# The second gmlp block of a step, moved behind the gate products of the first half tile

### What is the reference?

```python
z = h @ w_in
zu, zv, xr, gr = split(z)                     # 512 columns each
# gmlp, in chunks of 128 tokens
u = gelu(zu); v = layer_norm(gelu(zv), ln_v_g, ln_v_b)
y_g = u * (tril(w_s) @ v + b_s)               # per chunk and head
# recurrence
xc = causal_dwconv(xr)                        # 4 taps
r = sigmoid(xc @ w_a + b_a); i = sigmoid(xc @ w_x + b_x)     # block diagonal
a = exp(-8 * r * softplus(-lam)); b = sqrt(1 - a*a) * (i * xc)
h_t = a_t * h_(t-1) + b_t
y_r = gelu(gr) * h
y = concat(rms_norm(y_g), rms_norm(y_r)) @ w_out
```

### Which lines change?

In the eight steps, `g_uv(2 * j1 + 1)` on TensorE goes from its place ahead of the transposes and the spatial products to behind the gate products of the first half tile; its two gelus on ACT go behind the tanhs of that half tile; and the unit list, which gives out the bank pairs, has the block behind R and I of half 0. In the first part of the ACT program two casts of the step t = -1 change their place in the text only, as that step has no gmlp block.

```diff
--- before.py
+++ after.py
@@ -314,8 +314,10 @@
             if kv(t - 1) is not None:
                 lun.append(("K", kv(t - 1), 0))
             if j is not None:
-                lun += [("UV", 2 * j, 0), ("UV", 2 * j + 1, 0)]
+                lun.append(("UV", 2 * j, 0))
             lun += [("R", t + 1, 0), ("I", t + 1, 0)]
+            if j is not None:
+                lun.append(("UV", 2 * j + 1, 0))
             lun += [("R", t + 1, 1), ("I", t + 1, 1)]
             if i is not None:
                 lun.append(("Y", 0, i))
@@ -853,8 +855,6 @@
                     own_norm(t + 2)
                 if t == 1:
                     k_stat()
-                if j1 is not None:
-                    g_uv(2 * j1 + 1)
                 if t == N_PRE:
                     gates(t + 1, 0)
                 if t == 4:
@@ -873,6 +873,8 @@
                     e.wait_ge(c_wab, 32)
                 if t != N_PRE:
                     gates(t + 1, 0)
+                if j1 is not None:
+                    g_uv(2 * j1 + 1)
                 if N_PRE <= t < NS - 2:
                     own_norm(t + 2)
                 if t + 1 < N_PRE:
@@ -1329,15 +1331,16 @@
                         k_norm()
                     if t == 4:
                         g_rowsum()
-                    if j1 is not None:
-                        g_gelu(2 * j1)
-                        g_gelu(2 * j1 + 1)
-                    if j3 is not None:
-                        g_tev(j3)
                     if t == -1:
                         cast_x(2, 0)
                         cast_x(2, 1)
+                    if j1 is not None:
+                        g_gelu(2 * j1)
+                    if j3 is not None:
+                        g_tev(j3)
                     tanh(t + 1, 0)
+                    if j1 is not None:
+                        g_gelu(2 * j1 + 1)
                     if t == 0:
                         k_square()
                     cast(t + 1, 1)
```

### What does the profiler show before the change?

The page is one execution under the profiler, slowest core; times in us unless marked ns, Lnnn a source line. Parts: engine busy times, 40 slices in busy tenths (PEclk is TensorE's granted clock), DMA queues, the critical chain, the costliest instruction groups (busy, mean ns, idle before and its releaser), DMA issues.

```text
span 1198.7 us, 20639 instructions; the slowest of 8 cores (1187.6 to 1198.7 us)
## 1 busy us (share of the span) xinstructions
PE 1034.2 (86%) x7643; PEld 733.6 (61%) x7643; DVE 765.0 (64%) x1006; ACT 738.1 (62%) x1067; POOL 85.2 (7%) x130
## 2 busy tenths in 40 slices
PE   2665578888778776898899989999999999999996
PEld 1221233344333333487576668888888888888885
DVE  2899788999998999877567783343333434343432
ACT  3898799999998779876567764232333333242322
POOL 1000011221211110010010000000000000000000
PEclk9877788888988877999899999999999999999998
DMA  8565958636345575589689534010101010101000
GB/s 266 168 112 127 161 96 147 105 75 163 65 98 110 116 132 88 104 165 194 124 158 264 192 145 168 1 72 1 71 1 71 2 71 1 71 2 71 1 36 36
DMA packets 19074, 121.50 MB, mean 101 GB/s; under 512 B 2336, under 2 KB 2720, under 8 KB 11680
## 3 DMA queue, kind: packets, MB, share of 16 engines
q0 software_dynamic: 10944, 65.80, 29.9%
q1 hardware_dynamic: 8032, 54.39, 13.3%
HBM read 142.99 MB, written 42.99 MB: 155 GB/s over the span
## 4 chain that ended last, share of the span: by engine, by line
PE 60%; DVE 16%; issue 9%; ACT 9%; DMA 4%; DVEq 1%; ACTq 0%; SPq 0%; POOLq 0%
PE pmem L1077 13%; PE pmem L1059 13%; PE pmem L1062 13%; ACT mem L1101 8%; PE pmem L671 7%; DVE mem L1564 5%; DVE mem L1572 5%; DMA mem<-xs 3%; DVE mem L1646 3%; PE pmem L958 2%; PE pmem L937 2%; PE pmem L816 2%; PE pmem L774 2%; DVE mem L1568 1%; DVE mem L1858 1%
## 5 line engine op out<-in xcount | busy, mean ns | idle before, releaser
L1101 ACT ACTIVATE mem<-pmem 128x512 f32<-128x512 f32 (+5 forms) x242 | 162.2, 688 | 324.6 <-PE pmem L1062 189.6
L1101 ACT ACTIVATE mem<-mem 128x512 f32<-128x512 f32 (+9 forms) x326 | 319.0, 1027 | 44.2 <-DVE mem L1564 25.6
L1572 DVE SCALAR_TENSOR_TENSOR mem<-mem 128x512 f32<-128x512 f32 (+4 forms) x408 | 256.0, 693 | 35.3 <-ACT mem L1101 34.9
L1101 ACT ACTIVATE mem<-pmem,mem 128x256 f32<-128x256 f32 (+1 forms) x352 | 182.2, 589 | 60.3 <-DVE mem L1568 27.4
L671 PE MATMUL pmem<-mem 128*128 128x512 bf16 x640 | 181.5, 449 | 42.6 <-DVE mem L1564 42.5
L1564 DVE TENSOR_TENSOR mem<-mem,pmem 128x512 bf16<-128x512 f32 (+1 forms) x96 | 69.5, 730 | 191.4 <-ACT mem L1101 190.3
L1564 DVE TENSOR_TENSOR mem<-mem 128x1024 f32<-128x1024 f32 (+3 forms) x97 | 151.2, 1567 | 54.9 <-ACT mem L1101 43.4
L1059 PE MATMUL pmem<-mem 128*128 128x256 bf16 x1408 | 182.5, 273 | 0.0
L1062 PE MATMUL pmem<-mem 128*128 128x256 bf16 x1408 | 182.5, 273 | 0.0
L671 PEld LDWEIGHTS pmem<-mem 128*128 128x128 bf16 x640 | 71.0, 113 | 152.4 <-issue 106.7
L1077 PE MATMUL pmem<-mem 128*128 128x256 bf16 x1408 | 155.8, 273 | 0.0
(11 more groups left out here) (94 smaller groups left out, 751.4 us busy)
## 6 DMA issues: line engine op xcount, KB each, us to landing
mem<-h1d SPq DMA_DIRECT2D x14, 1024.0 KB, 6.0
mem<-xs POOLq DMA_DIRECT2D x13, 1024.0 KB, 9.0
h1d<-mem POOLq DMA_DIRECT2D x8, 1024.0 KB, 10.8
outp<-mem SPq DMA_DIRECT2D x16, 512.0 KB, 2.6
mem<-xs SPq DMA_DIRECT2D x6, 1024.0 KB, 21.1
mem<-w_uvg SPq DMA_DIRECT2D x3, 2048.0 KB, 12.7
h1d<-mem SPq DMA_DIRECT2D x6, 1024.0 KB, 4.5
mem<-wdb POOLq DMA_DIRECT2D x2, 2816.0 KB, 11.7
```

The lines of the kernel that those rows point to most:

```text
L1101: return e.activation(out=out, in_=in_, func=func, **kw)
L1572: return e.scalar_tensor_tensor(out=out, in0=a, scalar=s, in1=b, op0=op0, op1=op1)
```

### How long did it take before?

| | us |
|---|---|
| time before, median of 3 runs | 1199.1 |
| lowest and highest run | 1195.51, 1328.78 |
| profiled execution: its own time | 1200.27 |
| profiled execution: span of the slowest core | 1198.7 |
| busy in the span: PE, DVE, ACT, POOL | 1034.2, 765.0, 738.1, 85.2 |

### What was predicted before the run?

DVE was taken to set the pace, ACT close behind. Delays of 1.4 us on ACT and about 1.4 us on TensorE, side by side, against a faster projection, gave 1 us net over eight steps, 8 us: 1207 us, range 1194 to 1224.

### Faster or slower?

Run time went up by 2.3%.

| | before | after |
|---|---|---|
| median | 1199.36 us (4 runs) | 1227.03 us (4 runs, 1226.08 to 1227.76) |
| ratio to before, 95% interval | | 1.0234 (1.0219 to 1.0248): slower |
| profiled execution, own time and span | 1200.27 us, 1198.7 us | 1227.09 us, 1225.5 us |

A forecast was written before the change was run, and what follows sets the result against it.

The forecast's parts named there:

- DVE sets the pace of these steps, with ACT close behind.: Eight gmlp steps of about 31 us: in one, DVE busy 29.59 of 30.60 us, ACT 27.33, PE 25.67.
- DVE's weights, not the block, hold up the spatial products, so that TensorE only idles longer there: TensorE ahead of the spatial products: taking the block's 3.62 us away from there only makes it idle longer.
- the spatial products would come some 1.7 us forward in the steps with key and value products: Steps where TensorE is late: removing the block ahead of the spatial products brings them some 1.7 us forward.
- No table load is added.: ACT: no extra table load expected, since gelus and tanhs follow one load before the change.
- The block waits until ACT has emptied the pair of the first tanhs.: Second block behind the gate products: needs that pair, so starts at about 334.1 us, when the input projection started before.
- The block takes 3.62 us there, so ACT waits 2.6 us for it.: ACT, after four tanhs of 2.42 us beginning at 332.86, waits 2.6 us for the moved block.
- The two gelus that come later no longer fill ACT's time ahead of the tanhs, 1.2 us more.: ACT ahead of the tanhs: 1.2 us more wait, making ACT about 3.9 us later in all.
- The projection, at 5.30 us after an idle stretch, may take 3.6 us when the idle time is gone.: Next projection on TensorE: may shorten from 5.30 to 3.6 us, set against the two delays.
- The two delays, on ACT and on TensorE, run side by side and slack takes most of them: 1 us per step.: Each step: ACT's net 1.4 us and TensorE's about 1.4 us overlap; with the faster projection, 1 us net.
- the 1.4 us put down: TensorE: projection ends 3.6 us later, its evacuation has about 2 us of slack, about 1.4 us left.
- The strongest way to the slower side: ACT becomes the pacemaker, 31 us, 1230 us.: Nothing absorbs ACT's 3.9 us in each of eight steps: 31 us, 1230 us; chance of slower overall 0.11.

### Why was the prediction wrong?

The forecast was 1207 us, at most 1224; the change took the kernel from 1199.4 to 1227.0 us, 2.3% slower.

**The main cause** is that the change puts the second gmlp block, with all its time, into the ring that paces a step, that is, the chain of waits that leads from an engine's work back to the same work one step later: tanhs of half tile 0, block, input projection, gate products of half tile 1, their tanhs, ACT's work (in half of the steps then DVE's weights and the spatial products) back to the tanhs of half tile 0. Before, it stood ahead of spatial products that wait for DVE anyway. With half of the block's sum left out, the changed kernel gets 16.4 us faster (ratio to before 1.0097 instead of 1.0234) and the kernel before 1.1 us (0.9991).

Point by point:

- *DVE sets the pace of these steps, with ACT close behind.* Not so in the changed kernel: DVE's share of the chain that ended last falls from 16% to 11% and ACT's rises from 9% to 15%.
- *DVE's weights, not the block, hold up the spatial products, so that TensorE only idles longer there.* Right: the wait grew from 13.1 to 28.7 us between 150 and 440 us. That the spatial products would come some 1.7 us forward in the steps with key and value products brought no time that the runs show: in the kernel before, second blocks 1.7 us shorter were worth 1.1 us in all.
- *No table load is added.* Right: 67 before and after. The Trainium skill (ScalarE: Activation LUTs, section "Table sets: the hidden batching unit") has functions loaded as named sets, so that only a change of set costs a load; the trace agrees, with the gelus, the copy and the tanhs behind one load of 1.28 us.
- *The block waits until ACT has emptied the pair of the first tanhs.* Right: 7.6 us of such waits in eight steps.
- *The block takes 3.62 us there, so ACT waits 2.6 us for it.* This is the term that was mis-sized. It took 5.0 to 6.6 us (75.3 us for 256 products of both blocks, where 16 blocks of 3.62 us would be 57.9), and ACT waited 5.3 us per step, 42.0 us in all. The 3.62 us were read at a place where TensorE had just worked without a pause. At the new one it comes after an idle stretch, narrow products and a wait for the tanhs: in a step of the changed kernel the granted clock was 0.57 in the 6.7 us ahead of the block and 0.62 in the block, so mostly at the lower of its two levels (1.2 and 2.4 GHz). The trace of before had this price: the projection that stood in this place, of 16 products of the same shape, took 5.31 us (333.98). With TensorE kept busy just ahead of it, by repeated products, the block took 3.6 to 4.3 us (granted clock 0.99 in the step looked at), and 6.6 us of the time came back although the repeats cost some themselves. The Trainium skill (TensorE: Matmul & The Clock Gate, section "What's actually happening") calls the throttled clock the default that activity releases; these two runs agree.
- *The two gelus that come later no longer fill ACT's time ahead of the tanhs, 1.2 us more.* This did not show: ACT's waits for gate products fell from 8.9 to 3.0 us between 150 and 440 us.
- *The projection, at 5.30 us after an idle stretch, may take 3.6 us when the idle time is gone.* Right: 3.61 us in nearly all steps, and the group of the projections fell from 181.5 to 163.2 us. But the prediction took this gain without its other side: the projection of half 0 handed its place behind the gate products, and the low clock there, to the block. 18.3 us were saved in the projections, and the blocks took 17.4 us more.
- *The two delays, on ACT and on TensorE, run side by side and slack takes most of them: 1 us per step.* This is the step of the argument that failed. (On TensorE, 3.6 us less about 2 us of slack is also 1.6 us and not the 1.4 us put down.) They are links of one chain: ACT's tanhs release the block, the block delays projection and gate products, and these delay ACT's next tanhs. The slack was read in the old order, in which the projection could start while ACT did the tanhs. Seven of the steps grew by 2.7 us each and the last by 6.4 us. With ACT's two late gelus moved behind its cast and squares, only 12.7 us came back (ratio 1.0128), as ACT then waited for the gate products instead: 33.6 us of waits, against 45.0. With the block also put behind the projection, 18.1 us came back in all (1.0083), and the six middle steps had their old length (185.8 against 184.6 us).
- *The strongest way to the slower side: ACT becomes the pacemaker, 31 us, 1230 us.* Near in size, but given as the unlikely case. Its mechanism was a part of what happened: ACT waited and the time grew with it, but through a ring that runs over TensorE as well, which is why mending the order on ACT alone returned less than half of the 27.7 us.

Open: how much of the loss is the low clock in the block as such. 6.6 us came back in the run that raised it, 15.4 us is the time by which the blocks themselves got shorter, and between the two the runs don't decide. They overlap with the other shares, so these are not to be added.

### What carries over to other kernels?

When work is moved to where it waits for one engine and another waits for it, write down the whole ring from that engine back to itself, with the moved work in it, before any slack is taken off; slack read in the old order belongs to the old ring. Take a product's duration from a place with the same idle time ahead of it, not from where it stood. And to see if a piece of work is on the path, leave half of it out, in the kernel before too: 1.1 against 16.4 us says more than any share of busy time.

### What did the hardware show?

- The low clock is moved about rather than removed. Projections 18.3 us shorter and blocks 17.4 us longer nearly cancel in busy time, but a long product in the ring costs more than one beside it.
- The clock was low in a stretch in which TensorE was busy for most of the time. These windows of the changed kernel are the stretch ahead of the block, the block, and what follows (length, then busy us of PE, PEld, DVE, ACT, POOL, then PEclk):

```profile
309.20:315.90 6.70, 5.13 (x20) 1.88 (x20) 6.70 (x9) 6.58 (x10) 0.00 (x0) 0.57 0.93 306
315.90:321.80 5.90, 5.83 (x17) 2.19 (x18) 5.62 (x6) 0.78 (x2) 0.00 (x0) 0.62 0.00 1
321.80:328.10 6.30, 4.67 (x36) 2.18 (x35) 2.98 (x4) 5.97 (x10) 1.53 (x3) 1.00 0.51 83
```

  TensorE was busy for 5.13 of 6.70 us with 16 products of 128 columns and 4 of 512, at a granted 0.57, and was at 1.00 only behind the block. With the wait ahead of the spatial products filled by repeated products, these ran at 0.23 instead of 0.29 us each, and still the block after them took 6.17 us, behind a wait of 1.69 us. With that wait filled too it took 3.65 us.
